# Seven block products in place of eight for the gate and up projections of a feed-forward layer, with the down product between them

## What was changed

For blocks 1 to 10 of each layer, the gate block and the up block (256 columns by 1024 depth by 1024 tokens each) are cut in two along each of the three dimensions and computed by seven block products in place of eight, in the manner of Strassen and Winograd. GpSimd forms four differences and sums of quarter blocks of the weights for each, and splits seven half-chunks where it split four for the same columns; VectorE forms four sums of quarter blocks of the input once per layer (`t1` to `t4`, from unsplit copies that ScalarE keeps in `boundary`); and VectorE adds the products together in PSUM, six additions for each of gate and up. The order in a body is now gate of block b + 1, down of block b, up of block b + 1; gate has PSUM banks 0 to 3, down and up share banks 4 to 7. Weights lie in a ring of six half slots. Block 0 and the last down product are as before. `Y` is written by the first body instead of being cleared first, and small constants of a later stage are made between the additions of the first body.

```diff
+RING_PHASES = ("ffn0_one", "ffn0", "ffn1_one", "ffn1")
...
+    def two(w, c0, step):
+        return [column_chunk(w, c0, step), column_chunk(w, c0 + P, step)]
+
+    def seven_products(l, b, step):
+        return two(A["ffn_w_gate"][l], 256 * (b + 1), step) + down(l, 256 * b, step) + two(A["ffn_w_up"][l], 256 * (b + 1), step)
+
     def ffn(l):
         return [(f"ffn{l}_first", 1, gate_up(l, 0, 0)),
-                (f"ffn{l}", (FF_BLOCKS - 1) // 2, gate_up(l, 256, 512) + down(l, 0, 512) + gate_up(l, 512, 512) + down(l, 256, 512)),
+                (f"ffn{l}_one", 1, seven_products(l, 0, 0)),
+                (f"ffn{l}", FF_BLOCKS - 2, seven_products(l, 1, 256)),
                 (f"ffn{l}_last", 1, down(l, D_FF - 256, 0))]
...
+        elif name in RING_PHASES:
+            slots = (turn % SLOTS, (turn + 1) % SLOTS, (turn + 2) % SLOTS, (turn + 1) % SLOTS, 3, (turn + 2) % SLOTS)
...
-    def product(pe, o, l_hi, l_lo, r_hi, r_lo, first, last):
-        pe.matmul(o, l_hi, r_hi, start=first, stop=False)
-        pe.matmul(o, l_hi, r_lo, start=False, stop=False)
-        return pe.matmul(o, l_lo, r_hi, start=False, stop=last)
+    def product(pe, o, l_hi, l_lo, r_hi, r_lo, first, last, onto=False):
+        pe.matmul(o, l_hi, r_hi, start=first, stop=False, skip_group_check=onto)
+        pe.matmul(o, l_hi, r_lo, start=False, stop=False, skip_group_check=onto)
+        return pe.matmul(o, l_lo, r_hi, start=False, stop=last, skip_group_check=onto)
...
+                if kept and h:
+                    e.activation(kept[k // 4][:, k % 4, :], ps[:, 6 + k % 2, :], ACT.Copy, scale=col(pre, k)).then_inc(sem("ffn_kept"), 1)
...
+                if kept and h:
+                    e.wait_ge(sem("ffn_kept"), KT * keeps + k + 1)
+                else:
+                    wait(e, "h_hi", KT * h + k + 1)
...
+        def place_of(p):
+            r = (2 * turn + p) % 6
+            w = slice(r % 2 * HALF, (r % 2 + 1) * HALF)
+            return w_hi[r // 2][:, w], w_lo[r // 2][:, w]
...
-        def pe_gate_up(e, b, name, at, i, begun=0):
-            for c in range(begun, 4):
-                e.wait_ge(split, stream.number(name, at + c, i))
-                if not begun:
-                    e.wait_ge(*f_full(b - 1, c // 2))
-                    e.wait_ge(y_added, 8 * (b - l) - 4 + c + 1)
-                columns(e, stream.slot(name, at + c), c, H_hi, H_lo).then_inc(multiplied, 1)
...
+        moving = ((lambda k: (H_hi[:, k, t_first], H_lo[:, k, t_first])),
+                  (lambda k: (t1_hi[:, k, :], t1_lo[:, k, :])),
+                  (lambda k: (t3_hi[:, k, :], t3_lo[:, k, :])),
+                  (lambda k: (t2_hi[:, k, :], t2_lo[:, k, :])),
+                  (lambda k: (H_hi[:, 4 + k, t_second], H_lo[:, 4 + k, t_second])),
+                  (lambda k: (H_hi[:, k, t_second], H_lo[:, k, t_second])),
+                  (lambda k: (H_hi[:, 4 + k, t_first], H_lo[:, 4 + k, t_first])))
+        bank_of = (0, 1, 2, 3, 1, 2, 0)
+        t_needed = (None, "t1_lo", "t3_lo", "t2_lo", None, "t4_lo", None)
+
+        def pe_first(e):
+            e.wait_ge(split, stream.number(first, 3))
+            e.wait_ge(kept, 8 * (l + 1))
+            columns(e, stream.slot(first, 3), 3, H_hi, H_lo).then_inc(multiplied, 1)
+
+        def pe_products(e, k, at, body_0):
+            b = 4 if at == UP else 0
+            for p in range(7):
+                hi, lo = place_of(at + p)
+                e.wait_ge(made, nth(k, at + p))
+                if body_0 and at == GATE and t_needed[p]:
+                    e.wait_ge(*begun(t_needed[p]))
+                if p in (0, 2):
+                    if at == UP:
+                        e.wait_ge(y_added, in_bodies(8, k) + 7 + p // 2)
+                    elif not body_0:
+                        e.wait_ge(*gated(k, p // 2))
+                    elif p == 0:
+                        e.wait_ge(*begun("gated0"))
                     else:
-                        e.wait_ge(*f_full(b + 1, q // 2))
-                    for t in range(2):
-                        ins = token_rows(e, s, 2 * q + t, 2 * q + t, f_hi[par_], f_lo[par_])
-                    ins.then_inc(multiplied if q == 3 else down_part, 1)
+                        e.wait_ge(*begun("ready0"))
+                elif p in (4, 5):
+                    e.wait_ge(*sums_made(k, at, p - 3))
+                elif p == 6:
+                    e.wait_ge(*copied(k, at))
+                for kk in range(4):
+                    w = slice(kk * P, (kk + 1) * P)
+                    r_hi, r_lo = moving[p](kk)
+                    ins = product(e, ps[:, b + bank_of[p], :], hi[:, w], lo[:, w], r_hi, r_lo, p < 4 and kk == 0, kk == 3, p > 3)
+                ins.then_inc(used, 1)
...
+        def pe_down(e, k, body_0=False):
+            e.wait_ge(*(begun("ready1") if body_0 else f_ready(k, 0)))
+            for u in range(8):
+                c, q = u // 4, u % 4
+                if q == 0:
+                    e.wait_ge(made, nth(k, DOWN + 2 * c + 1))
+                if u >= 2:
+                    e.wait_ge(y_added, in_bodies(8, k) + u - 1)
+                for t in range(2):
+                    for kk in range(2):
+                        ts = slice((2 * q + t) * P, (2 * q + t + 1) * P)
+                        hi, lo = place_of(DOWN + 2 * c + kk)
+                        ins = product(e, ps[:, 4 + 2 * (u % 2) + t, :], f_hi[:, kk, ts], f_lo[:, kk, ts], hi, lo, kk == 0, kk == 1)
+                if q == 3:
+                    ins.then_inc(used, 2)
+                else:
+                    ins.then_inc(down_part, 1)
...
+        def act_body(e, k):
+            def first_product(at, bank):
+                e.wait_ge(used, nth(k, at))
+                e.activation(firsts[at][:, :], ps[:, bank, :], ACT.Copy).then_inc(tanh_done, 1)
+
+            first_product(GATE, 0)
+            e.wait_ge(*sums_made(k, GATE, 6))
+            e.activation(tha[1][:, :], pair(1), ACT.Tanh, scale=0.5).then_inc(tanh_done, 1)
+            e.wait_ge(used, nth(k, GATE + 6))
+            e.activation(tha[0][:, :], pair(0), ACT.Tanh, scale=0.5).then_inc(tanh_done, 1)
+            first_product(UP, 4)
+            for t in (1, 0):
+                e.wait_ge(*f_full(k + 1, t))
+                e.activation(f_hi[:, t, :], pair(2 + t), ACT.Copy).then_inc(high_done, 1)
...
+        def gate(e, t, source):
+            e.scalar_tensor_tensor(tha[t][:, :], tha[t][:, :], 1.0, pair(source), ALU.add, ALU.mult).then_inc(f_dve, 1)
+
+        def fill(e, t, target):
+            e.scalar_tensor_tensor(pair(target), tha[t][:, :], 0.5, pair(target), ALU.mult, ALU.mult).then_inc(f_dve, 1)
+
+        def low(e, t, source):
+            e.tensor_tensor(f_lo[:, t, :], pair(source), f32(f_hi[:, t, :]), ALU.subtract).then_inc(f_dve, 1)
+
+        def dve_first(e):
+            o = dve_steps(e)
+            b11, b21 = (f32(H_hi[:, early, t_first]), f32(H_lo[:, early, t_first])), (f32(H_hi[:, late, t_first]), f32(H_lo[:, late, t_first]))
+
+            def t_low(name, out, source, hi):
+                e.wait_ge(*begun_high(name))
+                e.tensor_tensor(out, source, f32(hi), ALU.subtract).then_inc(f_dve, 1)
+
+            e.wait_ge(kept, 8 * (l + 1))
+            o(e.tensor_tensor(t1[:, :, :], t3[:, :, :], b11[0], ALU.subtract))
+            e.tensor_tensor(t1[:, :, :], t1[:, :, :], b11[1], ALU.subtract).then_inc(f_dve, 1)
+            e.tensor_tensor(t3[:, :, :], t2[:, :, :], t3[:, :, :], ALU.subtract).then_inc(f_dve, 1)
+            e.wait_ge(*begun("t3"))
+            e.tensor_tensor(t2[:, :, :], t2[:, :, :], t1[:, :, :], ALU.subtract).then_inc(f_dve, 1)
+            e.wait_ge(*begun("t2"))
+            t_low("t1_hi", t1_lo[:, :, :], t1[:, :, :], t1_hi[:, :, :])
+            e.wait_ge(*begun_tanh(0))
+            gate(e, 0, 0)
+            e.wait_ge(*begun("gated0"))
+            e.wait_ge(multiplied, stream.number(first, 1))
+            fill(e, 0, 1)
+            t_low("t3_hi", t3_lo[:, :, :], t3[:, :, :], t3_hi[:, :, :])
+            e.wait_ge(*begun_high("f_hi0"))
+            low(e, 0, 1)
+            o(e.tensor_tensor(t4[:, :, :], b21[0], t2[:, :, :], ALU.subtract))
+            e.tensor_tensor(t4[:, :, :], t4[:, :, :], b21[1], ALU.add).then_inc(f_dve, 1)
+            t_low("t2_hi", t2_lo[:, :, :], t2[:, :, :], t2_hi[:, :, :])
+            e.wait_ge(*begun_tanh(1))
+            gate(e, 1, 2)
+            e.wait_ge(*begun("gated1"))
+            e.wait_ge(multiplied, stream.number(first, 3))
+            fill(e, 1, 3)
+            t_low("t4_hi", t4_lo, t4[:, :, :], t4_hi)
+            e.wait_ge(*begun_high("f_hi1"))
+            low(e, 1, 3)
...
+        def dve_form(e, k, at):
+            b, total, both = (4 if at == UP else 0), sums[at], firsts[at]
+
+            def add(out, bank, other):
+                e.tensor_tensor(out, ps[:, b + bank, :], other[:, :], ALU.add).then_inc(formed, 1)
+
+            e.wait_ge(*copied(k, at))
+            e.wait_ge(used, nth(k, at + 1))
```

(246 more changed lines are left out.)

103 lines of the change are left out of this document (74 added, 29 removed).

## What the kernel has to compute

```python
def swiglu(h, w_gate, w_up, w_down):
    return (jax.nn.silu(h @ w_gate) * (h @ w_up)) @ w_down

def first_block(x, ...):
    for layer in range(DEPTH):                      # DEPTH = 2
        ...                                         # mixer, x = x + rmsnorm(m, ...)
        h = rmsnorm(x, ffn_pre_g[layer])
        x = x + rmsnorm(swiglu(h, ffn_w_gate[layer], ffn_w_up[layer], ffn_w_down[layer]), ffn_post_g[layer])
    return x
```

## Baseline

| | before |
|---|---|
| time, median of 3 runs | 3465.58 us (3464.81 to 3466.36) |
| profiled execution: span | 3466.3 us |
| TensorE matmul busy | 3365.0 us (97%), 15603 matmuls |
| VectorE busy | 1686.7 us (49%) |
| GpSimd busy | 1470.6 us (42%) |
| ScalarE busy | 768.0 us (22%) |
| TensorE on the chain that ended last | 80% |

### One profiled run, no edit

The page is one execution under the profiler, slowest core; times in us unless marked ns, Lnnn a source line. Parts: engine busy times, 40 slices in busy tenths (PEclk is TensorE's granted clock), DMA queues, the critical chain, the costliest instruction groups (busy, mean ns, idle before and its releaser), DMA issues.

```text
span 3466.3 us, 39332 instructions
## 1 busy us (share of the span) xinstructions
PE 3365.0 (97%) x15603; PEld 2743.2 (79%) x15603; DVE 1686.7 (49%) x1830; ACT 768.0 (22%) x1115; POOL 1470.6 (42%) x723
## 2 busy tenths in 40 slices
PE   8999899999999999998999999999999999999998
PEld 5777678788888888886888888887887777877787
DVE  5444423633233257777433333337567566664641
ACT  4333323000000033334100000014112223232211
POOL 4111765333333355455333333346663322414165
PEclk9999999999999999999999999999999999999999
DMA  5110042111111141123111111123223210211133
GB/s 173 31 31 28 19 136 79 47 49 48 48 48 48 48 140 49 43 61 130 47 49 48 48 48 48 48 73 128 85 77 116 73 40 30 57 30 51 37 125 112
DMA packets 242205, 227.92 MB, mean 66 GB/s; under 512 B 8828, under 2 KB 204068, under 8 KB 242104
## 3 DMA queue, kind: packets, MB, share of 16 engines
q1 hardware_dynamic: 221504, 183.46, 17.4%
q10 hardware_dynamic: 20600, 43.07, 3.5%
HBM read 188.65 MB, written 33.64 MB: 64 GB/s over the span
## 4 chain that ended last, share of the span: by engine, by line
PE 80%; DVE 8%; POOL 4%; ACT 3%; issue 3%; ACTq 1%; DMA 0%; DVEq 0%; SPq 0%; POOLq 0%
PE ps L357 25%; PE ps L359 25%; PE ps L358 25%; PE ps L642 1%; POOL Y L760 1%; PE ps L2575 1%; POOL w_lo L347 1%; PE ps L1153 1%; ACTq L2171 1%; DVE Y L806 1%; POOL w_hi L345 1%; DVE ml_st_lo L2817 1%; ACT b_junk L507 0%; DVE ml_st L2813 0%; PE ps L2021 0%
## 5 line engine op out<-in xcount | busy, mean ns | idle before, releaser
L345 POOL TENSOR_TENSOR w_hi<-raw,one_col 128x1024 fp32r<-128x1024 f32 x275 | 542.0, 1971 | 1765.1 <-PE ps L359 1750.2
L357 PE MATMUL ps<-H_hi,w_hi 128*128 128x512 f32 x2720 | 1081.7, 398 | 28.4 <-ACT Y L1237 5.5
L359 PE MATMUL ps<-H_hi,w_lo 128*128 128x512 f32 x2720 | 1062.3, 391 | 0.0
L358 PE MATMUL ps<-H_lo,w_hi 128*128 128x512 f32 x2720 | 1061.0, 390 | 0.0
L347 POOL TENSOR_TENSOR w_lo<-raw,w_hi 128x1024 fp32r<-128x1024 f32 x275 | 689.8, 2508 | 21.6
L357 PEld LDWEIGHTS ps<-H_hi,w_hi 128*128 128x128 f32 x2720 | 512.7, 188 | 141.0 <-issue 9.3
L359 PEld LDWEIGHTS ps<-H_hi,w_lo 128*128 128x128 f32 x2720 | 511.6, 188 | 108.0
L358 PEld LDWEIGHTS ps<-H_lo,w_hi 128*128 128x128 f32 x2720 | 512.6, 188 | 101.7 <-issue 1.9
L357 PE MATMUL ps<-w_hi,ffn_f_hi 128*128 128x512 f32 x704 | 274.1, 389 | 2.4 <-DVE ffn_f L1451 2.4
L358 PE MATMUL ps<-w_lo,ffn_f_hi 128*128 128x512 f32 x704 | 273.9, 389 | 0.0
L359 PE MATMUL ps<-w_hi,ffn_f_lo 128*128 128x512 f32 x704 | 273.9, 389 | 0.0
(11 more groups left out here) (485 smaller groups left out, 4649.5 us busy)
## 6 DMA issues: line engine op xcount, KB each, us to landing
raw<-in_w_in SPq DMA_DIRECT2D x49, 512.0 KB
raw<-in_ffn_w_gate SPq DMA_DIRECT2D x44, 512.0 KB
raw<-in_ffn_w_up SPq DMA_DIRECT2D x44, 512.0 KB
raw<-in_ffn_w_down SPq DMA_DIRECT2D x44, 512.0 KB
x_dram<-Y SPq DMA_DIRECT2D x32, 512.0 KB, 5.1
b_X<-x_dram SPq DMA_DIRECT2D x24, 512.0 KB, 5.4
raw<-in_ev_w_in SPq DMA_DIRECT2D x17, 512.0 KB
raw<-in_od_w_in SPq DMA_DIRECT2D x16, 512.0 KB
```

The source lines that it names most:

```text
L345: pool.tensor_tensor(w_hi[s][:, :n], raw[s][:, :n], one_col[:, :].broadcast_to([P, n]), ALU.mult).then_inc(split_hi, 1)
L357: pe.matmul(o, l_hi, r_hi, start=first, stop=False)
L358: pe.matmul(o, l_hi, r_lo, start=False, stop=False)
L359: return pe.matmul(o, l_lo, r_hi, start=False, stop=last)
```

## Measured

The edit saved 1.8% of the run time.

| | before | after |
|---|---|---|
| time, median | 3465.97 us (4 runs, 3464.81 to 3468.61) | 3405.61 us (4 runs, 3403.17 to 3406.27) |
| ratio after to before | | 0.9822, 95% interval 0.981 to 0.9834 |
| profiled execution: span | 3466.3 us | 3404.2 us |
| TensorE busy, matmuls | 3365.0 us, 15603 | 3267.7 us, 15123 |
| VectorE / GpSimd busy | 49% / 42% | 54% / 59% |

The kernel is 60.4 us faster, where 90 were forecast. The page of the kernel after shows that TensorE is still the busy engine, and its rows by slices (85 us each) dip furthest in the eighth, from 596 to 681 us: the first body of layer 0, where both the busy share and the granted clock stood at nine tenths before.

A forecast was written before the change was run, and what follows sets the result against it. TensorE was taken as the bound of the feed-forward loop: 3465.6 - 108.3 (matmuls) + 6 (hand-overs) + 10 (layer openings) + 2 (boundary copies) = 3376 us, with a range of 3357 to 3412 us.

The forecast's parts named there:

- first term: Feed-forward bodies, two layers: 20 x 24 matmuls fewer at 0.2257 us save 108.3 us while TensorE stays the bound.
- GpSimd's work for one turn of the loop: Steady body: eighteen half splits, 43.1 us, and eight additions, 13.0 us, make 56.1 us at most, against TensorE's 59.6 us.
- 26 had been estimated: Steady body: VectorE stays near 26 us, with twelve half-width sums added and the low part of f cheaper.
- The rival: Bodies: 0.3 us more for each of 44 GpSimd operations makes 69.3 us, total 3564 us; slower by over 0.2%: chance 0.04.
- the 6 us that were charged: Steady bodies: 0.3 us a body for waits where engines hand over, 6 us in all.
- The 2 us for extra copies in the two boundaries: Both boundaries: 2 us added to the time for the copies there.
- the opening of each layer: Layer start: ten VectorE 128x2048 operations, 24 to 62 us, some 40 covered; charged 5 us a layer, 10 us.
- the row of the low part of f: Steady body, VectorE: the low part of f should fall from 3.107 towards 1.2 us, since it reads PSUM too.

## Afterwards

### Why the prediction was right in its direction and short of the price

The forecast was 3376 us, with a range of 3357 to 3412; measured were 3405.61 us against 3465.97 before: inside the range, but with a gain of 60 us where 90 were forecast.

**The cause of the gain.** The time fell because 480 matmuls fewer run on TensorE, which stays the bound within the feed-forward bodies: it is busy for all 60 us of each steady stretch that was looked at, at 0.225 us a matmul. The forecast's first term, 480 x 0.2257 = 108.3 us, held: with 480 matmuls put back and everything else left as changed, the kernel took 3507.84 us, 102.2 us more, and the two layers alone 106.2 us more in the trace.

**GpSimd close to its limit.** That GpSimd's work for one turn of the loop, at most 56.1 us, would fit under TensorE's 59.6 us was right: it was busy for 52 us of 60 in the steady loop, and VectorE for 25, where 26 had been estimated. The rival, in which handing over makes GpSimd the pace, did not come about. Nor did the steady hand-overs cost the 6 us that were charged: no wait shows there. The 2 us for extra copies in the two boundaries do not show either: the waits there are the same before and after but for one of 0.55 us.

**The step that failed: the opening of each layer.** For this first body, where VectorE also forms its sums of the input, the forecast charged 5 us a layer, and for the wrong operations. The ten VectorE operations of 128x2048 took 2.3 to 3.3 us each, and what stands near them cost TensorE 2.3 to 2.4 us of waits in each layer. What was left out of the sum are VectorE's chains of small constants, which the change moves into the first body between what VectorE does for down and its additions for up (layer 0) and ahead of the next gate additions (layer 1). They stand nowhere in the sum, that is, at nothing. In the kernel before they ran in an opening in which TensorE waited 2.4 us behind them; now 41 of them held VectorE for 21.8 us, and TensorE, which needs the sums for its fifth product, waited 13.0 us. With these chains replaced by eight fills the kernel took 3377.17 us, 28.4 us less than the changed kernel. That this is 1 us from the forecast is in part luck: the 6 us of hand-overs, which did not come, stand against about 12 us at the end of the layers, which were not in the sum.

The size comes from GpSimd. A VectorE operation of 8 columns took 0.17 us while GpSimd was idle. While GpSimd ran 14 instructions of 1.0 to 1.3 us back to back, 14 of VectorE's 23 operations took 0.95 to 1.16 us; and with GpSimd held back until the chain was through, the same 41 operations took 9.1 us. The Trainium skill has the rule in "SBUF — State Buffer", Who interferes with whom: a VectorE instruction with two SBUF inputs contends with a GpSimd instruction that reads SBUF, one in a two-port mode contends with GpSimd too, and the one that issues first has the shared ports for its whole instruction while the other blocks. This case's trace agrees, 0.17 against 1.13 us for a product of two tensors of 8 columns. The trace of the kernel before held the same: there an operation of 8 columns took 1.79 and 2.26 us where it met GpSimd instructions of 1.90 and 2.41 us, and 0.17 us where it met none. The forecast had one effect of it in the row of the low part of f (3.107 us against 1.218 for an addition that reads PSUM; 1.23 us the one time that GpSimd was idle), and applied it to the large operations alone, where it adds a third or more (2.3 us against 3.0 to 3.3), and not to the small ones, where it multiplies by six.

**A second term that was left out: the last down product.** In the old order the f of a block (`silu(gate) * up`) was made while TensorE worked on the down product of the block ahead of it. With down ahead of up, the last block's f has nothing to cover it: TensorE waited 3.7 us in each layer, and ran at a granted clock of 0.50 for 3 to 6 us behind that, about 12 us in all. With 24 matmuls put into that place in each layer, 48 in all, the kernel took 3400.99 us, not more than the 3405.61 us without them: they fit into time that was lost.

**The sum as measured.** -108.3 us of matmuls; +26 us for the constants (waits of 13.0, 2.9 and 4.5 us with their restarts, and three stretches of half clock, 5 us together); +12 us at the two ends; +5 us of small waits at the two openings; -2.4 us for the waits that the constants caused before. That is -68 us. In the profiled executions the kernel after is 65.2 us ahead behind layer 1 and 62.1 us at the end, since the next stage is 2 us longer; the medians differ by 60.4 us. What makes the 3 us between the sum and the 65.2, and the 5 us from there to the medians, was not traced.

### What to carry to other kernels

A saving on the engine that is the bound is read from its steady stretch and is safe; what takes part of it back is found at the ends of the stage, so write down for each end what covers what before and after the change, and who is first to need the engine that has been given more to do. Do not count a chain of tiny VectorE operations by its own length when GpSimd is busy: here about one operation was held for each GpSimd instruction, and 23 operations took the time of 14 of these. Run it while GpSimd is idle, or spread it over gaps where nobody waits for VectorE. A reordering that makes a product early for one block leaves the last block of the loop without cover.

### What the runs showed of the hardware

- VectorE operations of 128x8 and 128x16 in SBUF took 0.17 or 0.18 us beside an idle GpSimd. Beside a busy one 14 of 23 took 0.95 to 1.16 us, about one for each GpSimd instruction, also where the operation reads one tensor only (`TENSOR_SCALAR`, 0.97 us at 652.98 us). It goes the other way as well: GpSimd's 128x512 additions on SBUF took 3.2 to 3.3 us while VectorE worked on 128x2048 tensors in SBUF, and 1.29 us in the steady loop, where VectorE's operations read PSUM for one operand.
- Behind a wait of 13.0 us, and behind some of 1.9 to 4.5 us, TensorE ran at a granted clock of 0.50 (1.2 of 2.4 GHz) for some 3 to 6 us: 0.43 us a matmul in place of 0.23. Behind the same wait of 1.9 us in the kernel with GpSimd held back it did not, so a short wait here cost its own length and up to 3 us more.
